# Branch and output weight blocks in ACT's queue, the first expert's slabs behind the last mixing round, and the last second-weight products unbroken

**Trace summary.** The page is one execution under the profiler, slowest core; times in us unless marked ns, Lnnn a source line. Parts: engine busy times, 40 slices in busy tenths (PEclk is TensorE's granted clock), DMA queues, the critical chain, the costliest instruction groups (busy, mean ns, idle before and its releaser), DMA issues.

```text
span 1453.7 us, 24021 instructions
## 1 busy us (share of the span) xinstructions
PE 1309.4 (90%) x9853; PEld 720.4 (50%) x9853; DVE 534.6 (37%) x1058; ACT 350.4 (24%) x639; POOL 192.6 (13%) x169
## 2 busy tenths in 40 slices
PE   6988989999999899999988988879988999889986
PEld 5977878887799633333333333223333333233332
DVE  7657675755366513223221322123221322122222
ACT  3644646555254411001000100001000100011001
POOL 2773563712120100000000000000000000000000
PEclk9999999999999899999999999999999999999998
DMA  5532313222279789999999999999999999999993
GB/s 170 153 117 82 96 61 88 64 81 64 73 242 377 262 357 408 413 424 427 426 425 425 424 427 425 425 422 426 426 426 424 425 426 427 424 424 427 426 425 131
DMA packets 92281, 457.70 MB, mean 315 GB/s; under 512 B 7451, under 2 KB 57731, under 8 KB 59411
## 3 DMA queue, kind: packets, MB, share of 16 engines
q1 hardware_dynamic: 91984, 456.13, 77.9%
q10 hardware_dynamic: 195, 0.05, 0.0%
HBM read 455.12 MB, written 1.05 MB: 314 GB/s over the span
## 4 chain that ended last, share of the span: by engine, by line
PE 44%; DMA 43%; DVE 6%; issue 2%; POOL 2%; ACT 1%; SPq 1%; ACTq 0%; DVEq 0%; PEldq 0%
DMA w1s<-in_expert_w_dram 42%; PE pair L2273 14%; PE bank L1767 5%; PE pair L1767 5%; PE bank L2318 4%; POOL w_lo L709 2%; DMA wring<-in_w_out_dram 1%; DVE mT L1386 1%; PE bank L2236 1%; DVE u L1208 1%; PE bank L2269 1%; PE pair L1765 1%; DVE u L1202 1%; PE pair L1915 1%; PE bank L1915 1%
## 5 line engine op out<-in xcount | busy, mean ns | idle before, releaser
L2273 PE MATMUL pair<-w1s,xg 128*64 128x512 f32 x2048 | 480.1, 603 | 75.0 <-DMA w1s<-in_expert_w_dram 65.7
L2273 PEld LDWEIGHTS pair<-w1s,xg 128*64 128x64 f32 x2048 | 140.2, 137 | 353.2 <-issue 253.1
L2318 PE MATMUL bank<-w2s,actT 128*64 128x512 f32 x1024 | 228.3, 598 | 0.0
L1615 DVE TENSOR_SCALAR ehot<-headones,same 128x128 fp32r<-128x128 f32 x33 | 9.5, 287 | 391.1 <-PE pair L2273 391.1
L709 POOL TENSOR_TENSOR w_lo<-wring,w_hi 128x512 fp32r<-128x512 f32 (+1 forms) x96 | 129.2, 1378 | 95.9 <-ACT w_hi L772 95.7
L2318 PEld LDWEIGHTS bank<-w2s,actT 128*64 128x64 f32 x1024 | 71.0, 137 | 141.2 <-issue 141.2
L1073 ACT ACTIVATE work<-work 128x512 f32<-128x512 f32 x32 | 20.2, 632 | 451.3 <-DVE work L1636 451.3
L1661 DVE TENSOR_TENSOR xs<-xs,pair 128x512 f32<-128x512 f32 x124 | 79.5, 682 | 114.4 <-PE pair L2360 114.4
L1626 DVE SCALAR_TENSOR_TENSOR eo_lo<-bank,slot_gate,eo_hi 128x512 fp32r<-128x512 f32 x32 | 24.0, 751 | 193.7 <-ACT eo_hi L1082 193.7
L1082 ACT ACTIVATE eo_hi<-bank,slot_gate 128x512 fp32r<-128x512 f32 x32 | 22.0, 688 | 289.9 <-PE bank L2318 289.9
L1767 PE MATMUL bank<-hT_hi,w_lo 128*128 128x256 f32 x184 | 52.8, 287 | 3.4 <-POOL w_lo L709 3.4
(11 more groups left out here) (516 smaller groups left out, 2059.2 us busy)
## 6 DMA issues: line engine op xcount, KB each, us to landing
w1s<-in_expert_w_dram SPq DMA_DIRECT2D x128, 2048.0 KB, 25.0
w2s<-in_expert_w_dram SPq DMA_DIRECT2D x124, 1024.0 KB, 23.1
wring<-in_w_in_dram SPq DMA_DIRECT2D x29, 1024.0 KB, 5.3
wring<-in_w_in_dram SPq DMA_DIRECT2D x8, 512.0 KB, 4.6
wring<-in_w_branch_a_dram SPq DMA_DIRECT2D x4, 1024.0 KB, 5.7
wring<-in_w_branch_b_dram SPq DMA_DIRECT2D x4, 1024.0 KB, 6.8
wring<-in_w_out_dram SPq DMA_DIRECT2D x4, 1024.0 KB, 9.6
w2s<-in_expert_w_dram SPq DMA_DIRECT2D x2, 2048.0 KB, 9.7
```

The costliest lines, as they stand in the source:

```text
L2273: last = pe.matmul(banks[1 + j // 2][64 * (j % 2):64 * (j % 2) + 64, :], x[:, k, :], w1s[:, k, 512 * j:512 * j + 512], start=False, stop=( ...
L2318: last = pe.matmul(banks[5][64 * dh:64 * dh + 64, :], actT[:, 2 * q + b, 64 * half:64 * half + 64], w2[:, f, 512 * dh:512 * dh + 512], sta ...
```

**Timings so far.**

| what | value |
|---|---|
| time, median of 3 runs (range) | 1457.31 us (1457.1 to 1457.68) |
| the profiled execution's own time / its span | 1455.88 us / 1453.7 us |
| PE busy | 1309.4 us (90%) |
| DVE / ACT / POOL busy | 534.6 / 350.4 / 192.6 us |
| read from HBM | 455.12 MB, 314 GB/s over the span |
| `w1s` slabs: count, size, median us from issue to landing | 128, 2048 KB, 25.0 |
| `wring` from `w_out`: count, size, median us to landing | 4, 1024 KB, 9.6 |
| `wring` from `w_branch_a` / `w_branch_b`, median us to landing | 5.7 / 6.8 |

**Reference program.**

```python
def hybrid_mixer(h, ...):
    z = h @ w_in
    ...
    merged = g_a * (y_a @ w_branch_a) + g_b * (y_b @ w_branch_b)
    return merged @ w_out

def moe_ffn(h, router_w, router_b, w1, b1, w2, b2):
    ...                                   # top 4 of 32 by router logits, softmax gates
    hid = t[tok_b] @ w1[e] + b1[e]        # 1024 -> 2048
    out = clamped_swiglu(hid) @ w2[e] + b2[e]   # 1024 -> 1024
    return out * gate_b[:, None]

def reference(x, ...):
    h = rms_norm(x, norm_mix_g[l])
    x = x + hybrid_mixer(h, ...)
    h = rms_norm(x, norm_ffn_g[l])
    x = x + moe_ffn(h, ...)
    return rms_norm(x, norm_final_g)
```

**Change tried.** SP asks for the ring's blocks only as far as the second `wa` block. After that it waits for both mixers' outputs and asks for all eight slabs of expert 0, with the router's weights between the first and the second weight's slabs, and for the experts' biases after the last `wb` product. The other nine ring blocks are asked for by ACT, in its own DMA queue, inside `branch_split`. At the end, `keep_sum` stands behind the last expert's second-weight products and not in their middle, and loads only the first token tile's sum; the second tile's is added by DVE (`last_added`). Its spread comes first.

```diff
--- before.py
+++ after.py
@@ -522,7 +522,7 @@
             "wo": w_out[0].rearrange("(k p) n -> p k n", p=P),
         }
 
-        ehot_ready, last_scattered = sem("ehot_ready"), sem("last_scattered")
+        ehot_ready, last_scattered, last_added = sem("ehot_ready"), sem("last_scattered"), sem("last_added")
         glu_half, lin_ready, gated_ready = sem("glu_half"), sem("lin_ready"), sem("gated_ready")
 
         FIRST_BANKS = (0, 3, bank_of[("log", 0)], bank_of[("log", 1)])
@@ -552,10 +552,9 @@
                         sp.wait_ge(w2_used, (i - 2) * 4 + (k + 1))
                     sp.dma_start(w2d[:, k, :], w2v[bass.ds(e, 1), :, k, :].rearrange("a p c -> (a p) c")).then_inc(w2_in[k], 16)
 
-            first_spread = block_index[("wb", 1)]
-            slabs_after = dict(zip(range(first_spread, len(blocks)), ((), (0,), (), (1,), (), (2,), (3,), (4, 5), (6, 7))))
-
-            for n, (kind, it) in enumerate(blocks):
+            last_by_sync = first_branch + 2
+
+            for n, (kind, it) in enumerate(blocks[:last_by_sync + 1]):
                 if n >= WRING:
 
                     await_filled(sp, last_tile(*blocks[n - WRING]))
@@ -574,27 +573,27 @@
                              "ga": C_GA, "gb": C_GB}[kind] + 256 * it
                     width = RANK if kind == "lr" else 256
                     sp.dma_start(dst[:, :, 0:width], win[:, :, first:first + width]).then_inc(ready, 16)
-                for slab in slabs_after.get(n, ()):
-                    load_slab(0, slab)
-                if n == first_spread:
-                    sp.wait_ge(yA_ready, ITERS)
-                    sp.wait_ge(yB_ready, ITERS)
-                    sp.dma_start(rw[:, :, :], router_w[0].rearrange("(k p) e -> p k e", p=P)).then_inc(late_in, 16)
-                    sp.dma_start(rb[:, :], router_b.broadcast_to([P, E])).then_inc(late_in, 16)
-                    sp.dma_start(ffn_g[:, :], norm_ffn_g.broadcast_to([P, D])).then_inc(late_in, 16)
-                if (kind, it) == ("wo", 2):
-
-                    b1v = expert_b1[0].rearrange("e (b h c) -> h e b c", b=2, h=2)
-                    b2v = expert_b2[0].rearrange("e (h c) -> h e c", h=2)
-                    for n in range(4):
-                        r = slice(E * n, E * n + E)
-                        sp.dma_start(b_raw[r, 0:2, :], b1v[n // 2]).then_inc(bias_in, 16)
-                        sp.dma_start(b_raw[r, 2, :], b2v[n // 2]).then_inc(bias_in, 16)
                 if n == 1:
                     sp.dma_start(w2a2[0:64, :], rwkv_w2[0]).then_inc(lora_in, 16)
                     sp.dma_start(w2a2[64:128, :], rwkv_a2[0]).then_inc(lora_in, 16)
                     sp.dma_start(g2[:, :], rwkv_g2[0]).then_inc(lora_in, 16)
                     sp.dma_start(gup[:, :], gla_gate_up[0]).then_inc(lora_in, 16)
+            sp.wait_ge(yA_ready, ITERS)
+            sp.wait_ge(yB_ready, ITERS)
+            for slab in range(W1_SLABS):
+                load_slab(0, slab)
+            sp.dma_start(rw[:, :, :], router_w[0].rearrange("(k p) e -> p k e", p=P)).then_inc(late_in, 16)
+            sp.dma_start(rb[:, :], router_b.broadcast_to([P, E])).then_inc(late_in, 16)
+            sp.dma_start(ffn_g[:, :], norm_ffn_g.broadcast_to([P, D])).then_inc(late_in, 16)
+            for slab in range(W1_SLABS, W1_SLABS + 4):
+                load_slab(0, slab)
+            await_filled(sp, last_tile("wb", 3))
+            b1v = expert_b1[0].rearrange("e (b h c) -> h e b c", b=2, h=2)
+            b2v = expert_b2[0].rearrange("e (h c) -> h e c", h=2)
+            for n in range(4):
+                r = slice(E * n, E * n + E)
+                sp.dma_start(b_raw[r, 0:2, :], b1v[n // 2]).then_inc(bias_in, 16)
+                sp.dma_start(b_raw[r, 2, :], b2v[n // 2]).then_inc(bias_in, 16)
             sp.wait_ge(sumsq_ready, 3 + 8)
             for k in range(2):
                 sp.dma_start(w2d_1[:, 2 * k:2 * k + 2, :], w2v[1, :, 2 * k:2 * k + 2, :]).then_inc(w2_1_in, 16)
@@ -774,11 +773,15 @@
             def branch_split(q):
 
                 n = first_branch + q
-                act.wait_ge(w_in_ready[n % WRING], ring_count[n])
                 if q == 1:
                     act.wait_ge(yB_ready, ITERS)
                 if q >= 2:
                     await_filled(act, last_tile(*blocks[n - 2]))
+                    if n + 1 < len(blocks):
+                        kind, it = blocks[n + 1]
+                        act.dma_start(wring[:, (n + 1) % WRING], branch[kind][:, :, 256 * it:256 * it + 256]
+                                      ).then_inc(w_in_ready[(n + 1) % WRING], 16)
+                act.wait_ge(w_in_ready[n % WRING], ring_count[n])
                 hi, _, slot = branch_parts(q)
                 for k in range(0, KD, 2):
                     act.activation(hi[:, k:k + 2, :], slot[:, k:k + 2, :], ACT.Copy).then_inc(branch_hi_ready, 1)
@@ -1098,8 +1101,13 @@
 
             act.preload_act_table(ACT.Sqrt)
             for tt in range(NT):
-                act.wait_ge(last_scattered, tt + 1)
-                act.activation(xg[:, tt, 0:4, :, :].rearrange("p k e s -> p (k e s)"), pairs[LAST_BANKS[tt]][:, :], ACT.Square,
+                if tt == 0:
+                    act.wait_ge(last_scattered, NT)
+                    whole_row = pairs[LAST_BANKS[0]][:, :]
+                else:
+                    act.wait_ge(last_added, 2)
+                    whole_row = acc[:, 1, :]
+                act.activation(xg[:, tt, 0:4, :, :].rearrange("p k e s -> p (k e s)"), whole_row, ACT.Square,
                                accum_out=stat[:, 10 + tt:11 + tt]).then_inc(last_sums, 1)
                 act.wait_ge(last_sums, 2 * tt + 1)
                 act.activation(stat[:, 12 + tt:13 + tt], stat[:, 10 + tt:11 + tt], ACT.Sqrt, bias=epsc[:, 0:1],
@@ -1678,20 +1686,26 @@
             dve.wait_ge(route_ready, 1)
             most = dve.value_load(over[0:1, 0:1], min_val=0, max_val=T)
             with dve.If(most > SLOTS):
-                for tt in range(NT):
-                    dve.wait_ge(last_scattered, tt + 1)
-                    for h in range(2):
-                        dve.tensor_copy(acc[:, tt, 512 * h:512 * h + 512], banks[LAST_BANKS[tt] + h][:, :]).then_inc(y_added, 1)
+                dve.wait_ge(last_scattered, 2)
+                for h in range(2):
+                    dve.tensor_copy(acc[:, 0, 512 * h:512 * h + 512], banks[LAST_BANKS[0] + h][:, :]).then_inc(y_added, 1)
+                for h in range(2):
+                    add_bank(1, h, LAST_BANKS[1]).then_inc(y_added, 1)
                 for at in range(UNROLL):
                     expert(E + at, at)
                 with dve.Fori(E // UNROLL + 1, PASSES * E // UNROLL) as turn:
                     for at in range(UNROLL):
                         expert(turn * UNROLL + at, at)
+                dve.wait_ge(last_scattered, 2 * NT)
+            dve.wait_ge(last_scattered, 1)
+            for h in range(2):
+                add_bank(1, h, LAST_BANKS[1]).then_inc(last_added, 1)
             dve.wait_ge(final_g_in, 16)
+            whole_rows = (pairs[LAST_BANKS[0]][:, :], acc[:, 1, :])
             for tt in range(NT):
                 dve.wait_ge(last_sums, 2 * tt + 2)
                 link(dve.reciprocal(stat[:, 14 + tt:15 + tt], stat[:, 12 + tt:13 + tt]))
-                dve.scalar_tensor_tensor(out=fin[:, tt, :], in0=pairs[LAST_BANKS[tt]][:, :], scalar=stat[:, 14 + tt:15 + tt],
+                dve.scalar_tensor_tensor(out=fin[:, tt, :], in0=whole_rows[tt], scalar=stat[:, 14 + tt:15 + tt],
                                          in1=final_g[:, :], op0=ALU.mult, op1=ALU.mult).then_inc(final_ready, 1)
 
 
@@ -2305,8 +2319,6 @@
                     scatter(i - 1, 1)
                 pe.wait_ge(actT_ready, i + 1)
                 for f in range(FF // P):
-                    if last_one and f == FF // P // 2:
-                        keep_sum(i)
                     q, half, b = f // 4, f // 2 % 2, f % 2
                     w2 = w2s
                     if isinstance(i, int) and i == 1:
@@ -2325,6 +2337,8 @@
                                 pe.sem_inc(w2_used, 1)
                         elif w2 is w2s:
                             last.then_inc(w2_used, 1)
+                if last_one:
+                    keep_sum(i)
 
             def scatter(i, tt):
 
@@ -2338,18 +2352,17 @@
             def keep_sum(i):
 
                 pe.wait_ge(y_added, 4 * i)
-                pe.wait_ge(lin_ready, 2 * i + 2)
-                for tt in range(NT):
-                    for h in range(2):
-                        pe.matmul(banks[LAST_BANKS[tt] + h][:, :], ident[:, :], acc[:, tt, 512 * h:512 * h + 512],
-                                  start=True, stop=False)
+                for h in range(2):
+                    pe.matmul(banks[LAST_BANKS[0] + h][:, :], ident[:, :], acc[:, 0, 512 * h:512 * h + 512],
+                              start=True, stop=False)
 
             def finish(n):
 
                 pe.wait_ge(eo_ready, n)
```

(5 more changed lines are left out.)

**Outcome.** The kernel now needs 0.78% more time.

| what | before | after |
|---|---|---|
| time, median (range) | 1457.2 us (1456.23 to 1457.68) | 1468.91 us (1466.68 to 1469.78) |
| ratio, 95% interval | | 1.0078 (1.0064 to 1.0091) |
| the profiled execution's own time / its span | 1455.88 / 1453.7 us | 1469.78 / 1467.3 us |
| first branch product starts | 414.65 us | 417.92 us |
| expert 0's first-weight products start | 507.33 us | 523.66 us |

The changed kernel is slower by 0.78%; the medians lie 11.7 us apart, the spans of the two profiled executions 13.6 us. The four moments place those 13.6 us. The profiled execution of after came 3.3 us later to the branch products, ahead of anything that the change touches: its granted clock in 20 to 40 us was 0.75, that of before 0.92. From the first branch product to expert 0 it then took 105.7 us and not 92.7: 13.1 us lost.

The account below looks back on a forecast made before the run. From about 540 us the expert weight stream, 427 GB/s with DMA engines full, was taken to bound the kernel. 1457.3 less 7.5 (expert 0 sooner) and 2.7 (tail) gave 1447.1, stated as 1448 us, within 1443 to 1466.

Parts of the forecast that it names:

- the new tail: At the end, four identity products remain of the eight (3.63 us) between the second weight's halves; estimated gain 2.7 us.
- the end moves with the start of expert 0: Expert weight stream can't run ahead of expert 0, so the end follows its start, plus what the tail gives.
- the idle time of 5.4 us: PE's lost time in 480 to 500 us, at the last output block; expected to go with ACT's queue.
- some 2 us of slow clock: Clock granted 0.77, then 0.88, around the last output block's wait; some 2 us expected to go with it.
- The 7.5 us: Gain ahead of expert 0 from ACT's queue: idle 5.4 us at the last output block and some 2 us slow clock.
- the sum: Whole kernel: 1457.3 - 7.5 - 2.7 = 1447.1 us, stated as 1448.
- turns by row: Ring starves beside expert 0's slabs; PE waits some 15 us in branch products, about 1464 us; slower given 0.31.

**Why the prediction was wrong.**

**Main cause.** ACT's weight blocks starve beside the first expert's slabs. A ring block comes in rows of 1 KB, a slab in rows of 16 or 8 KB, and the two queues moved equal numbers of rows and not of bytes: in the changed kernel's trace each moved 322 rows from 428 to 440 us, and those were 4.74 MB of slabs and 0.33 MB of ring blocks. The first two blocks that ACT asked for took 23.7 and 28.3 us to land, the third 17.7; before, in SP's queue, the median was about 6 us. PE waited 15.3 us in the branch products and ran at a granted clock of 0.67 from 440 to 460 us and 0.92 from 460 to 480. With the same bytes asked for from the same moment on, only cut to 1 KB rows, the kernel took 1456.1 us and not 1468.9; with the slabs held back until the ring was nearly empty, 1451.6 us. Expert 0's start, 13.1 us later against the first branch product, less the 2.5 us that the new tail gains, makes 10.6 of the 11.7 us between the medians; the last 1 us is not placed. The equal counts held at three lengths of the slab's rows: beside rows of 16, 4 and 1 KB the two queues moved 322 and 322, 953 and 954, 2090 and 2106 rows in those 12 us. Whether single rows alternate or a few at a time no run here shows.

**What bounds the end.** The prediction said that the end moves with the start of expert 0. In the changed kernel that held: expert 0 started 13.1 us later against the first branch product, and the last slab landed 13.0 us later. It didn't hold the other way. With the slabs asked for only after the second output block's products, expert 0 started 7.6 us sooner and only 1.7 us reached the last slab, as the stream was then already full from 480 us. The held-back slabs filled it themselves: both kernels had moved the same 42.7 MB from 400 to 540 us. So an earlier start pays only as far as bytes are moved sooner too. How much of the 7.6 us would reach the end with the slabs early and the ring unharmed no run shows.

**The step that failed.** Of the last output block's load, which stood behind expert slabs in SP's queue, the prediction said: "The ACT queue takes this block out of that line and asks for it a few microseconds sooner. I expect the idle time of 5.4 us to go and some 2 us of slow clock with it: 7.5 us." A queue of its own took the blocks out of the line and put them beside the line, where they got less (0.33 of 5.07 MB from 428 to 440 us). The 5.4 us at the last output block went (PE still waited 1.2 us, at the third), but 15.3 us came earlier. The 7.5 us were sound as far as expert 0's start: with the slabs out of the way it came 7.6 us sooner. What the sum put at nothing were the neighbours in the other queue: it named them as a rival and gave them no term. It also took all of the sooner start to reach the end.

**The slower side.** The prediction had named turns by row as its strongest way to slower, with a wait of "some 15 us in the branch products" (measured 15.3), the output blocks "about 8 us later" and 1464 us. No row of the kernel before showed two loaded queues; the row counts of three later traces do, and they are equal (322 and 322, 953 and 954, 2090 and 2106). The delay was mis-sized: expert 0 came 13.1 us later and the time was 1468.9. That path was given a chance of 0.31 and called nearly as likely as not, but the range ended at 1466, below what it led to. The 15.3 us less the 4.2 that the output blocks gave back are 11.1; the other 2 us of the 13.1 are, as an estimate, the low clock behind the long holes (0.67 from 440 to 460 us, 0.92 to 480).

**Two halves of the loss.** With the new tail alone the kernel took 1454.98 us; with ACT's queue added and the slabs one by one as before, 1462.16; with the slabs in one go, 1468.91. So the queue costs 7.2 us even with the slabs spaced, and the single go 6.7 us more. The spaced slabs, too, stand back to back at the output blocks, and there one ring block took 21.8 us.

**The tail.** The prediction put the new tail (the last second-weight products unbroken, four identity products behind them in place of eight between them) at 2.7 us; with the tail alone the kernel gained 0.17% (0.08 to 0.27%), some 2.5 us. In its trace 28.8 us pass from the last slab to the end, where it had been 33.2; 1.5 us of that is a better clock in the one trace (its 32 second-weight products took 7.04 us at 1.00; the two halves of before took 8.57, the first at 0.72).

**Why short rows didn't win.** With the slabs in 1 KB rows everything flowed at 341 to 348 GB/s and not at 427, and half of it, a ring block in 6.4 us, is under PE's pace of 5.7 us a block. The kernel took 1456.1 us, no less than with the tail alone.

**What stays open.** The first block took 11.7 us with 1 KB slab rows and 17.6 with 4 KB rows, where half of the bandwidth and an estimate by rows had given some 6 and 12. The traces show part of the rest: beside slabs the first row of a ring block moved some 4 us after it was asked for, with rows of 16, 4 and 1 KB alike, and with no slab beside it some 1 us after. From then on the row counts were even (322 and 322, 953 and 954, 2090 and 2106); the 1024 rows of a block, at the 954 in 12 us of the 4 KB run, take an estimated 12.9 us. Where the 4 us come from wasn't tested.

**What to carry to other kernels.**

A second queue was no priority here: the load of 1 KB rows beside the load of 16 KB rows got as many rows, 322, and so 0.33 of 5.07 MB. So urgent short-row loads belong ahead of the bulk in the same queue (where ring blocks had medians of 5.7 and 6.8 us before), or the bulk has to wait until they are asked for and landed. Before moving loads to another queue, compare the row lengths and the bytes of everything that will be under way beside them, and not only who stands ahead of whom in the line. And where a later stage is bound by a stream, count an earlier start only as far as the stream's bytes come sooner with it: here 1.7 of 7.6 us were left.

**What the runs showed of the hardware.**

- Two loaded queues moved the same number of rows, to within 1%, at each of three lengths: 322 and 322 in 12 us beside 16 KB rows, 953 and 954 beside 4 KB rows, 2090 and 2106 beside 1 KB rows. So the queue of 1 KB rows got 0.33, 0.96 and 2.12 MB in that time.
- The first block of 1 MB in 1 KB rows took 23.7 us to land beside 16 KB rows, 17.6 us beside 4 KB rows, 11.7 us beside 1 KB rows, and branch blocks with no slab beside them took 4.9 and 5.3 us in the median.
- Two loads of 1 KB rows shared the engines in halves (2.08 and 2.12 MB in 12 us), at 341 to 348 GB/s in all; the stream of 16 and 8 KB rows carried 427 from 540 to 560 us in the kernel before.
- With four slabs of 2 MB in its queue, SP's next ask but one, of 16 KB, took 17.74 us to issue; sixteen asks of 512 KB in 1 KB rows took 36.13 us. SP itself was held up, not only its transfers.
- In 20 to 40 us, ahead of all that was changed, the one trace of the kernel before had a granted clock of 0.92, the traces of the six other kernels 0.75 to 0.81, and these came 1.2 to 3.3 us later to the first branch product. Whether that is chance or comes with the new code isn't shown. Moments of two traces are best compared against a common mark.
